# One decoder layer on eight cores: order of weight casts, of mask matmuls and of the last slot's tail

### Which function is being tuned?

```python
def diff_attention(q, k, v, lam):            # causal, q blocks of 128, dh = 64
    sc = einsum('bqhmd,bkhmd->bhmqk', q_blk, k) * dh ** -0.5      # two maps m
    sc = where(key_pos <= q_pos, sc, -inf)
    p = softmax(sc, axis=-1)
    w = p[:, :, 0] - lam * p[:, :, 1]
    return einsum('bhqk,bkhe->bqhe', w, v)

mod = silu(c) @ w_ada + b_ada                                     # (4, 6 * 1024)
sh1, sc1, g1, sh2, sc2, g2 = split(mod, 6)
h = modulate(x, sh1, sc1)                                         # x: (4, 8192, 1024) f32
q, k, v_a, z = split(h @ w_in, [512, 1024, 1536])                 # w_in: (1024, 2560)
a = rms_norm(diff_attention(q, k, v_a, lam), subln_g) * 0.8
u, vs = split(gelu(z), 2)
mixed = concat([a, spatial_gating(u, vs, ...)]) @ w_out           # (1024, 1024)
x = layer_norm(ALPHA * x + (1 + g1) * mixed)
h = modulate(x, sh2, sc2)
f = (silu(h @ w_gate) * (h @ w_up)) @ w_down                      # 1024 -> 2816 -> 1024
x = layer_norm(ALPHA * x + (1 + g2) * f)
```

### Which lines change?

1. ScalarE casts only the first four halves of `w_in` ahead of the list. Halves 4 to 7 are cast after the four `k` groups of the own half in slot 0, one after each, and halves 8 and 9 after the first two `v` groups of the other half (of t = 1).
2. In a batch on the diagonal the mask matmuls of both pairs are issued before the scores of both. Those of a pair wait for the exp that frees the pair's banks, where before the masks and scores of the first pair were issued before the wait of the second.
3. The bias row of adaLN has two buffers; the first two rows are loaded at the start.
4. In the tail the last head of the last slot is copied from PSUM straight into `mixT`. The load of the other three heads is issued at the start of the tail, the order of the groups `d` (down product), `fin` (transpose of the head) and `a` (output product) is another: `a` of the last slot comes after three groups `d` instead of four, and one group `d` more stands between `a` and `t` (transposes).

```diff
@@ -116,10 +116,10 @@
         out += two("k", j, 1, h) + x_steps(j, 0, 2 * h, 2 * h + 2)
     out += [("kst", j, 1)]
     for h in range(4):
-        out += two("k", j, 0, h) + zn1[h:h + 1]
+        out += two("k", j, 0, h) + zn1[h:h + 1] + ([("wc", 4 + h)] if j == 0 else [])
     out += [("kst", j, 0)]
     for tb in range(4):
-        out += two("v", j, 1, tb) + zn2[tb:tb + 1]
+        out += two("v", j, 1, tb) + zn2[tb:tb + 1] + ([("wc", 8 + tb)] if j == 0 and tb < 2 else [])
     out += [("vst", j, 1)]
     for tb in range(4):
         out += two("v", j, 0, tb) + (x_steps(j + 1, 1, 2 * tb, 2 * tb + 2) if j + 1 < NSLOT else [])
@@ -268,9 +268,9 @@
     order += weave(attention(136, len(BATCHES)), fill)
     last = NSLOT - 1
     d = [down(last - 1, g) for g in range(8)]
-    order += [("tail",)] + d[0] + [("epb", last, 3, 1), ("epc", last, 3, 1), ("epd", last, 3, 1)] + d[1]
-    order += [("ep2", last, 3, 1), ("fin", last, 3), ("mst", last, 3), ("ml", last)] + d[2] + d[3] + stage_a(last) + d[4]
-    order += [("ln1b", last, 0), ("ln1b", last, 1)] + d[5] + [("ln1b", last, 2), ("ln1b", last, 3)]
+    order += [("tail",), ("ml", last)] + d[0] + [("epb", last, 3, 1), ("epc", last, 3, 1), ("epd", last, 3, 1)] + d[1]
+    order += [("ep2", last, 3, 1)] + d[2] + [("fin", last, 3)] + stage_a(last) + d[3] + [("ln1b", last, 0), ("ln1b", last, 1)]
+    order += d[4] + [("ln1b", last, 2), ("ln1b", last, 3)] + d[5]
     order += down_and_t(last - 1) + stage_gu(last)
     for g in range(8):
         order += down(last, g)
@@ -446,7 +446,7 @@
         Kst = [b16(73728 + 4096 * t, 2048).rearrange("p (h n) -> p h n", h=4) for t in range(2)]
         Vst = [b16(81920 + 4160 * t, 2080).rearrange("p (h k e) -> p h k e", h=4, k=4) for t in range(2)]
         Qst = b16(90240, 2048).rearrange("p (h n) -> p h n", h=4)
-        brow = f32(94336, 1024)
+        brow = [f32(94336, 1024), f32(143488, 1024)]
         wch = [f32(98432 + 4096 * i, 1024) for i in range(4)]
         gv = [f32(114816 + 2048 * t, 512) for t in range(4)]
         vn = b16(123008, 2048).rearrange("p (t n) -> p t n", t=4)
@@ -489,7 +489,7 @@
         all_rdy = sem("all_rdy")
         lam_sum, lam_exp, lam_rdy, silu_c = sem("lam_sum"), sem("lam_exp"), sem("lam_rdy"), sem("silu_c")
         wch_ld = [sem("wch_ld%d" % b) for b in range(4)]
-        brow_ld, mod_used, mod_acc, fold_rdy = sem("brow_ld"), sem("mod_used"), sem("mod_acc"), sem("fold_rdy")
+        brow_ld, mod_used, mod_acc, fold_rdy = [sem("brow_ld%d" % i) for i in range(2)], sem("mod_used"), sem("mod_acc"), sem("fold_rdy")
         f_mm, fev_a, fev_d = sem("f_mm"), sem("fev_a"), sem("fev_d")
         x_ld = [sem("x_ld%d" % k) for k in range(8)]
         x_mod = sem("x_mod")
@@ -594,7 +594,8 @@
 
             for q in range(4):
                 chunk_load(q)
-            e.dma_start(out=brow[0:1, :], in_=b_ada[0:1, 0:1024]).then_inc(brow_ld, 16)
+            for i in range(2):
+                e.dma_start(out=brow[i][0:1, :], in_=b_ada[0:1, PARTS[i] * 1024:PARTS[i] * 1024 + 1024]).then_inc(brow_ld[i], 16)
             n_mst = 0
             ends = {}
             for i, t in enumerate(TILES):
@@ -612,9 +613,10 @@
                             x_load(0, kc)
                         wi_load(2)
                         wi_load(3)
-                    if step[2] == 0 and step[1] > 0:
-                        e.wait_ge(mod_acc, step[1])
-                        e.dma_start(out=brow[0:1, :], in_=b_ada[0:1, PARTS[step[1]] * 1024:PARTS[step[1]] * 1024 + 1024]).then_inc(brow_ld, 16)
+                    i = step[1]
+                    if step[2] == 0 and i > 1:
+                        e.wait_ge(mod_acc, i - 1)
+                        e.dma_start(out=brow[i % 2][0:1, :], in_=b_ada[0:1, PARTS[i] * 1024:PARTS[i] * 1024 + 1024]).then_inc(brow_ld[i % 2], 16)
                 elif kind == "x":
                     j, t, kc = step[1:]
                     tau = 2 * j + 1 - t
@@ -684,9 +686,10 @@
                 elif kind == "ml":
                     j = step[1]
                     group_done(e, ("a", j - 1, 3, 1))
+                    nh = 3 if j == NSLOT - 1 else 4
                     for b in range(2):
-                        e.wait_ge(mst_d[b], 32 * (j + 1))
-                    e.dma_start(out=mixT[:, 0:4, :], in_=mixs[j, :, 0:4, :]).then_inc(mix_ld, 16)
+                        e.wait_ge(mst_d[b], 32 * j + 16 * ((nh + 1 - b) // 2))
+                    e.dma_start(out=mixT[:, 0:nh, :], in_=mixs[j, :, 0:nh, :]).then_inc(mix_ld, 16)
                     e.wait_ge(gost_d, 16 * (j + 1))
                     e.dma_start(out=mixT[:, 4:8, :], in_=mixs[j, :, 4:8, :]).then_inc(mix_ld, 16)
                 elif kind == "yst":
@@ -716,23 +719,28 @@
                     e.wait_ge(kr_ld[r], 16 * (en // NR + 1))
                 if n == FIRST[j]:
                     e.wait_ge(q_ld[j % 2], 16 * (j // 2 + 1))
+                masks = [[(t,) + seen(n, 2 * pair + t) for t in range(2)] for pair in range(2)]
+                masks = [[x for x in pair if x[2] is not None] for pair in masks]
                 for pair in range(2):
                     g = 2 * n + pair
-                    after(e, p_rdy, g - 1)
-                    edges = [(t,) + seen(n, 2 * pair + t) for t in range(2)]
-                    masks = [(t, tb, mask) for t, tb, mask in edges if mask is not None]
-                    bank = [ps[2 * (g % 2) + m] for m in range(2)]
+                    if masks[pair]:
+                        after(e, p_rdy, g - 1)
                     for m in range(2):
-                        for t, tb, mask in masks:
+                        for t, tb, mask in masks[pair]:
                             c = t * 256 + tb * 128
-                            e.matmul(out=bank[m][:, c:c + 128], lhsT=identb[:, :], rhs=mask[:, :], start=t == masks[0][0], stop=False,
-                                     skip_group_check=True)
+                            e.matmul(out=ps[2 * (g % 2) + m][:, c:c + 128], lhsT=identb[:, :], rhs=mask[:, :],
+                                     start=t == masks[pair][0][0], stop=False, skip_group_check=True)
+                for pair in range(2):
+                    g = 2 * n + pair
+                    if not masks[pair]:
+                        after(e, p_rdy, g - 1)
                     for t in range(2):
                         kt = (starts[pair] + t) % 8
                         for m in range(2):
-                            ins = e.matmul(out=bank[m][:, t * 256:t * 256 + 256], lhsT=Kr[r][64 * m:64 * m + 64, kt * 128:kt * 128 + 128],
+                            ins = e.matmul(out=ps[2 * (g % 2) + m][:, t * 256:t * 256 + 256],
+                                           lhsT=Kr[r][64 * m:64 * m + 64, kt * 128:kt * 128 + 128],
                                            rhs=QT[j % 2][64 * m:64 * m + 64, h, half * 256:half * 256 + 256],
-                                           start=(t == 0 and not masks), stop=True, skip_group_check=True)
+                                           start=(t == 0 and not masks[pair]), stop=True, skip_group_check=True)
                     ins.then_inc(s_rdy, 1)
 
             def values(n):
@@ -847,6 +855,8 @@
                         tile_loaded(e, "wo", j, dh)
                         if dh == 0:
                             e.wait_ge(mix_ld, 32 * (j + 1))
+                            if j == NSLOT - 1:
+                                evacuated(e, ("fin", j, 3))
                     for c in range(4 * half, 4 * half + 4):
                         ins = e.matmul(out=bk, lhsT=mixT[:, c, tb * 128:(tb + 1) * 128], rhs=tile_of("wo", j, dh)[:, c, :],
                                        start=(c == 0), stop=(c == 7))
@@ -892,10 +902,14 @@
         def act_program(e):
             e.wait_ge(ld_ccol, 16)
             e.activation(out=cact, in_=cact, func=AF.Silu).then_inc(silu_c, 1)
-            for s in range(10):
+
+            def wi_cast(s):
                 e.wait_ge(wst_ld[s % 2], 16 * (s // 2 + 1))
                 e.activation(out=W[WI_ORDER[s // 2]][:, 4 * (s % 2):4 * (s % 2) + 4, :], in_=wst[s % 2].rearrange("p (k n) -> p k n", k=4),
                              func=AF.Identity).then_inc(wi_rdy, 1)
+
+            for s in range(4):
+                wi_cast(s)
             stored = 0
 
             def ring_load(en):
@@ -928,6 +942,8 @@
                 if kind == "lam":
                     e.wait_ge(lam_sum, 1)
                     e.activation(out=lsum[:, 2:4], in_=lsum[:, 0:2], func=AF.Exp).then_inc(lam_exp, 1)
+                elif kind == "wc":
+                    wi_cast(step[1])
                 elif kind == "ring":
                     for en in range(NR - 1):
                         ring_load(en)
@@ -1007,9 +1023,9 @@
                     n_used += 1
                 elif kind == "mb":
                     i = step[1]
-                    e.wait_ge(brow_ld, 16 * (i + 1))
+                    e.wait_ge(brow_ld[i % 2], 16 * (i // 2 + 1))
```

(6 more changed lines are left out.)

### What did one profiled run look like?

The page is one execution under the profiler, slowest core; times in us unless marked ns, Lnnn a source line. Parts: engine busy times, 40 slices in busy tenths (PEclk is TensorE's granted clock), DMA queues, the critical chain, the costliest instruction groups (busy, mean ns, idle before and its releaser), DMA issues.

```text
span 2639.5 us, 56450 instructions; the slowest of 8 cores (2629.1 to 2639.5 us)
## 1 busy us (share of the span) xinstructions
PE 2403.4 (91%) x20428; PEld 1339.8 (51%) x20428; DVE 1301.6 (49%) x2634; ACT 1290.8 (49%) x1453; POOL 526.5 (20%) x392
## 2 busy tenths in 40 slices
PE   2588899999998899999999999999999999999896
PEld 1244455555554555555555555555555555555442
DVE  4265775674576445345445434444433344343564
ACT  1224455555555555555555545555555555554010
POOL 0021230221222130014005100500320050033054
PEclk9799999999999899999999999999999999999898
DMA  8857889979646545345553655554464455445342
GB/s 242 232 164 158 186 192 207 228 177 221 170 133 218 203 146 171 131 170 187 173 175 130 217 163 176 172 187 158 158 215 157 156 176 186 154 155 181 123 167 83
DMA packets 179925, 461.74 MB, mean 175 GB/s; under 512 B 17478, under 2 KB 55110, under 8 KB 159948
## 3 DMA queue, kind: packets, MB, share of 16 engines
q1 hardware_dynamic: 103052, 303.44, 36.0%
q10 hardware_dynamic: 73728, 135.30, 17.1%
q0 software_dynamic: 2880, 19.40, 5.8%
HBM read 431.20 MB, written 65.67 MB: 188 GB/s over the span
## 4 chain that ended last, share of the span: by engine, by line
PE 75%; DVE 10%; issue 5%; DMA 4%; ACT 3%; POOL 1%; SPq 1%; ACTq 1%; DVEq 0%; POOLq 0%
PE pst L870 22%; PE pst L751 16%; PE pst L881 11%; PE pst L733 9%; PE pst L851 3%; PE pst L803 3%; PE pst L810 2%; PE pst L817 2%; PE pst L831 2%; ACT PT L923 2%; PE pst L824 2%; DMA Kr<-KTs 1%; DMA R<-w_ada 1%; PE pst L858 1%; DMA R<-w_in 1%
## 5 line engine op out<-in xcount | busy, mean ns | idle before, releaser
L923 ACT ACTIVATE PT<-pst 128x1024 bf16<-128x1024 f32 x1088 | 1053.5, 1024 | 685.4 <-PE pst L733 683.6
L870 PE MATMUL pst<-R 128*128 128x512 bf16 x2816 | 652.1, 380 | 27.2 <-DVE R L1195 14.5
L751 PE MATMUL pst<-Vr,PT 128*128 128x129 bf16 x8448 | 581.1, 221 | 4.8 <-DVE Ocp L1119 4.3
L751 PEld LDWEIGHTS pst<-Vr,PT 128*128 128x128 bf16 x8448 | 486.3, 98 | 121.0 <-issue 120.6
L870 PEld LDWEIGHTS pst<-R 128*128 128x128 bf16 x2816 | 264.8, 98 | 311.9 <-issue 41.4
L733 PE MATMUL pst<-QT,Kr 64*128 64x256 bf16 x4352 | 354.3, 274 | 18.9 <-ACT PT L923 17.9
L881 PE MATMUL pst<-R 128*128 128x512 bf16 x1408 | 327.3, 382 | 2.5 <-DVE R L1203 2.0
L733 PEld LDWEIGHTS pst<-QT,Kr 64*128 64x128 bf16 x4352 | 161.6, 94 | 237.9 <-issue 211.6
L1195 DVE SCALAR_TENSOR_TENSOR R<-R,pst 128x512 f32<-128x512 f32 x176 | 120.9, 687 | 324.2 <-ACT R L982 324.0
L982 ACT ACTIVATE R<-pst 128x512 f32<-128x512 f32 x176 | 105.3, 598 | 240.9 <-PE pst L870 235.2
L1203 DVE SCALAR_TENSOR_TENSOR R<-R,pst 128x512 bf16<-128x512 f32 x176 | 121.0, 688 | 201.2 <-PE pst L870 199.5
(11 more groups left out here) (109 smaller groups left out, 2075.5 us busy)
## 6 DMA issues: line engine op xcount, KB each, us to landing
Vr<-Vs ACTq DMA_DIRECT2D x256, 260.0 KB, 5.2
Kr<-KTs ACTq DMA_DIRECT2D x256, 256.0 KB, 4.4
R<-wg_b SPq DMA_DIRECT2D x40, 1024.0 KB, 7.5
R<-wu_b SPq DMA_DIRECT2D x40, 1024.0 KB, 7.9
R<-xT SPq DMA_DIRECT2D x128, 256.0 KB, 11.6
R<-wd_b SPq DMA_DIRECT2D x32, 1024.0 KB, 8.1
R<-w_ada SPq DMA_DIRECT2D x48, 512.0 KB, 10.2
R<-wo_b SPq DMA_DIRECT2D x16, 1024.0 KB, 8.2
```

The source lines that it names most:

```text
L751: ins = e.matmul(out=Oacc(m, tb), lhsT=PT[n % 2][:, pair, m, t, tb * 128:(tb + 1) * 128], rhs=Vr[r][:, (starts[pair] + t) % 8, 0:129], sta ...
L870: ins = e.matmul(out=bk, lhsT=tile_of(wk, j, fg)[:, kc, fl * 128:(fl + 1) * 128], rhs=hT2[:, kc, :], start=(kc == 0), stop=(kc == 7))
L923: e.activation(out=dst, in_=src, func=AF.Exp, scale=0.125).then_inc(p_rdy, 1)
```

### How fast was the old version?

| | before |
|---|---|
| time, median of 3 runs | 2640.45 us (2635.7 to 2640.95) |
| profiled execution, its own time | 2641.09 us |
| span of its slowest core (5) | 2639.5 us; all cores 2629.1 to 2639.5 |
| PE, DVE, ACT, POOL busy | 91%, 49%, 49%, 20% |
| chain that ended last | PE 75%, DVE 10%, issue 5%, DMA 4%, ACT 3% |
| waits of score matmuls (L733) for exp (L923) | 17.9 us in 47 waits, the longest 1.3 us |
| waits of mask matmuls (L728) for exp (L923) | 2.3 us in 6 waits |
| matmuls at L728 (masks) | 512, 4 for each pair of a batch on the diagonal |
| second store of V to DRAM in slot 0 (L638, issued at 126.31 us) | 12.3 us from issue to landing |
| DMA busy share, 120 to 136 us | 1.02 to 1.11 |

### Did it help?

About level: a run takes 0.42% less time than it did.

| | before | after |
|---|---|---|
| time, median | 2639.01 us (2635.7 to 2640.95, 4 runs) | 2626.93 us (2624.95 to 2627.93, 4 runs) |
| ratio, 95% interval | | 0.9958 (0.9943 to 0.9973) |
| profiled execution, its own time | 2641.09 us | 2627.93 us |
| span of its slowest core | 2639.5 us (core 5) | 2626.4 us (core 4) |
| spans of all cores | 2629.1 to 2639.5 us | 2616.5 to 2626.4 us |

The change is faster by 11 us (7 to 15). Three stretches of each core's span show where. Numbers are after less before, mean of the 8 cores: from the first `k` matmul to the first mask matmul -3.8 us; from there to the last score matmul -5.0; from there to the last down matmul -3.5.

The account below looks back on a forecast made before the run. TensorE's order was taken to set the end (busy 91% of the span, 75% of the chain of waits). Masks 14, start 4 and tail 3 us off 2640.45 gave 2619.5; with some turning into waits, 2621 us, range 2611 to 2630.

Parts of the forecast that it names:

- 14 us for the masks: Batches on the diagonal: masks of both pairs ahead of the scores save 0.22 us in each of 64 batches, 14 us.
- 4 for the start: Start: TensorE's 26.2 us wait goes, but ring loads wait for the V store landing at 138.6; 4 us kept.
- 3 for the tail: Tail: the transposes' 5.39 us wait for VectorE goes, but the new direct copy is itself waited for; 3 us saved.
- 0.22 us for two changes fewer: Diagonal batches: 0.11 us is lost at each change between 128-row and 64-row operands; two fewer save 0.22 us a batch.
- 64 batches: 14 us: Attention: the 512 mask matmuls make 64 batches, each counted as saving 0.22 us, 14 us in all.
- strongest way to the other side: Diagonal batches: held-back first-pair scores cost some 0.4 us in each of 64, start keeps nothing; about 2649 us; slower 0.04.
- the binding chain: Start: first ring loads wait for the V store's landing; behind them stand ScalarE's exp for lambda and VectorE's next steps.
- Bias rows: Start: loading the adaLN bias rows early brings nothing, since their loads weren't waited for.
- Allowance: Whole kernel: some saved time turns into waits for other engines, so 2621 us was said instead of 2619.5.

### Why was the prediction right, and where a term of it was not?

2621 us were predicted, with 2611 to 2630; 2626.93 were measured. The way and the range were right. Three terms were summed, 14 us for the masks, 4 for the start and 3 for the tail. Start and tail came out at about their size and hold most of the measured gain; the masks brought about 2 us. That the time still fell into the range is in part luck: with 2 us for the masks the same sum gives 2640.45 - 9 = 2631.5, just outside it, and a second measurement of the whole change was 2631.0.

**The main cause of the 11 us:** no single part, but start and tail more than the masks. From the first `k` matmul to the first mask the two executions of the whole change are 3.8 and 3.9 us shorter than the kernel before, the kernel with the later casts alone 3.4, and that with everything but the masks 2.1, each as the mean of the cores. From the last score to the last down matmul every kernel with the new order is 3.5 to 4.7 us shorter. The masks gave about 2. From the 137th batch to the last score, where attention is least disturbed, the four executions with all masks ahead are 2.2 to 3.5 us shorter than before, and those of the four kernels with unchanged masks 0.1 to 0.7 (means of cores, which differ among themselves by up to 7 us); in the batches before that, most of those on the diagonal lose, some 1 us in all. For the whole change that makes 9 to 11 us, in the intervals of both its measurements (11 us, 7 to 15, and 8, 4 to 13). The whole change without the masks kept 4 us (2 to 7), less than start and tail should bring; within these intervals the two agree.

**Masks, 14 us predicted, about 2 found.** The prediction took 0.22 us for two changes fewer between 128-row and 64-row operands, from a batch's 1.30 us against a plain batch's 0.54. The trace after shows 1.09 instead of 1.30 us: the price was right to a hundredth. The Trainium skill, page "TensorEngine Tiling (Array Packing)", section "Key Properties", says that a change of tiling mode drains TensorE. The trace agrees that a change costs time: four masks followed by four more masks take 0.23 us, four masks followed by scores 0.32. That it is a drain no run here shows.

The step that failed is "64 batches: 14 us". It multiplies a saving of TensorE's time by all batches, also by those where TensorE is not what the next step waits for. The effect of each batch was read from the starts of the score matmuls, with the new mask order alone against the kernel before: 35 batches gained, nearly all 0.21 us, and 26 lost, mostly 0.22. Of the 26, 19 belong to the second half of a head's queries. Nearly all of these have no other matmuls ahead of the next scores, and TensorE waits there for ScalarE's exp, in most of them 0.19 us before and 0.52 us now. There the new order does harm: the exp of the first pair starts 1.03 us after the first mask instead of 0.81, because the second pair's masks stand ahead of the first pair's scores, and the row of exps of 1.02 us each passes that on. Waits for exp rose from 20.0 to 27.0 us on core 5. With masks ahead only in the first halves of the heads' queries, 24 batches gained and 6 lost, and waits of scores for exp stayed at 17.2 us; with masks ahead only in the second halves 11 gained and 19 lost.

The prediction's strongest way to the other side was that the second pair's masks hold back the first pair's scores until the exp before is done, for 0.4 us in each of 64 batches. That is what happened in four of the seven other losing batches, the first halves of slot 1: TensorE's wait for exp ahead of the second pair's masks rose from 0.21 to 0.53 us, and the first pair's scores now stand behind it. For two of the last three, in slot 0, the cause stays open. In the 19 second halves it is the time of the masks themselves, 0.22 us, that holds the scores back. The profile before had the clue that was not used: 46 waits of score matmuls for exp inside attention, 17.7 us in all. Some waits of PE are no cost of PE's at all, but places where its time is free.

**Start, 4 us predicted, 3.4 to 3.9 found, in one kernel 2.1.** TensorE's standing still ahead of the `v` groups, 26.2 us on the core that the prediction read and 20.5 to 27.5 over all, went, and most of it came back, as said. On the slowest core it came back as 11.4 us for the first cast and 12.0 us for an evacuation behind an x tile that the DMA delivered at 117.6, which the prediction's text did not name. What it did name as the binding chain, V store, ring loads, exp for lambda, VectorE, holds: on all eight cores the first ring load follows the store's landing by 0.2 us, where before it came 1.6 to 6.3 us behind it. The prediction's 4 us is that gap on one core, 4.0; the mean of the eight is 3.0. But the landing itself can be moved. With four w_ada loads of 512 KB taken out of the x tiles' way, the projections of slot 0 ended 15.8 us earlier than before, 8.4 of them were lost again behind the V store, and 7.4 us were kept, 4.0 more than with the later casts alone.

**Tail, 3 us predicted, 3.5 to 4.7 found.** The transposes' wait of 5.4 us is gone and the direct copy is waited for, 1.9 us, as predicted; that alone would be 3.5. Three things were not foreseen and nearly cancel. A new wait of 4.9 us for a w_down tile, whose buffer comes free later in the new order, is by itself larger than that 3.5. Against it, a wait of 2.7 us of the last head's transposes for VectorE is gone, and so are matmuls at a lower granted clock: behind that wait 44 of them took 11.35 instead of 9.66 us. So the size is right in part by luck.

**Bias rows, nothing predicted.** The start is no shorter with them (2.1 to 3.9 us gained) than without (3.4).

**Allowance.** 1.5 us were set aside for saved time that turns into waits. That mechanism was the largest error, some 12 us of the masks' 14: 29 batches without their 0.21 us, and 26 x 0.22 us lost.

### What carries over to other kernels?

A saving on the busiest engine counts only at the sites where that engine's next step waits for nobody: take the number of sites from the waits in the trace, not from the instruction count. Whatever is put ahead of the work that releases another engine delays that engine, so where exp is what the next scores wait for, nothing that can come later belongs ahead of the scores. After taking away a large wait at the start, follow the chain for the next thing that arrives by its own clock, here a store that has to land before it is read again, and then ask what stands ahead of that thing in its queue. When a term of a sum comes out at its size, still check its parts: in the tail a wait that was not foreseen was paid for by another that was not counted.

### What did the runs show of the hardware?

- Going from four 128-row matmuls of 128 columns to four 64-row matmuls of 256 columns, or back, cost 0.32 us a block, and staying in one kind 0.22 to 0.23: 0.1 us a change; 31 of the 35 batches that gained by two changes fewer gained 0.21 us.
- A store of 520 KB to DRAM took 11.4 to 15.4 us to land among other transfers on the three cores shown, and the load that needs it was issued 0.2 us after the landing; ScalarE's wait for it is put down to "issue" in ScalarE's rows (14.78 us), not to the DMA.
- In the tail the granted clock of TensorE was 1.00 before each wait. Behind a wait of 1.92 us it stayed at 1.00. Behind waits of 2.68, 4.86 and 5.39 us the next 4 us were granted 0.60, 0.50 and 0.50, that is wholly or mostly the lower of the two levels, 1.2 GHz.
